# Values gathered and multiplied four steps further behind the rows, in a one-layer hybrid decoder

## The chip, the cores and the metric

The kernel runs on one core of a Trainium2 chip. The metric is device time in microseconds (us); the times of several executions and one profiled execution are given. The engines are PE (TensorE), DVE (VectorE), ACT (ScalarE), POOL (GpSimd) and SP (SyncE); 16 DMA engines move data.

## The reference

One layer runs over 256 prompt tokens and 32 sample tokens (8 sequences of 4): HGRN2 and NSA attention heads, a cross-attention into 256 memory tokens, and a retrieval of experts, each followed by a layer norm. The change touches the retrieval alone:

```python
qh = (x @ w_q).reshape(n, PEER_HEADS, 2, PEER_KEY_DIM)       # 8 heads
s = jnp.einsum('nhcd,hckd->nhck', qh, sub_keys)              # scores of 2 x 128 keys
... top 16 of each half, top 16 of their 256 sums -> 16 experts idx and softmax gates per head
h = gelu(sum_d x[n, d] * peer_u[idx, d])                     # one number per token and expert
y[n] = sum over 8 heads x 16 experts of gate * h * peer_v[idx]
```

So every token gathers 128 rows of `peer_u` and the 128 rows of `peer_v` with the same indices, 4 KB each.

## The kernel before

The prompt part of the layer runs first (matmuls with weights streamed by SP). From about a quarter of the time on, the retrieval runs as a *stream* of numbered steps `n`, and the work of the sample tokens is woven between its steps.

**The stream.** There are 9 groups of `PICK` = 32 steps: 4 groups for each of the two prompt tiles of 128 tokens (two heads at a time), and one for the 32 sample tokens, whose 8 heads fill the 128 partitions. In step `n = 32 g + k`, column `k` of group `g` has one expert for each of 128 partitions.

- POOL gathers the 128 rows of `peer_u` for column `k` into one of 6 row slots (`uslot`), when DVE has freed the slot (`u_free`), and, 32 steps behind, the 128 rows of `peer_v` of column `m = n - 32` into one of 10 value slots, when PE has used it (`v_done`). Both are indirect DMAs of 512 KB. The first ten values are issued early, at n = 12 to 21. The last 24 values may also use the row slots (`value_places`).
- DVE multiplies the row tile with the tokens and sums it into `hcur[:, k]` (line 1251).
- After the 32 columns of group `g`, ACT applies gelu (`gcur`, line 896), DVE multiplies it with the softmax gates `Wg` into `w4` (line 1259, shown as tile w), PE turns `w4` (line 1728), and DVE spreads it into the masked weights `wz` (line 1265). These belong to k = 0, 1, 2 and 3 of the next group.
- PE multiplies four value tiles at a time with `wz` into the two PSUM banks of y (line 1744, a *set*: 16 matmul records), at step `n = m + 37`, after `wz` and the landing of the four; each set adds one to `v_done`.
- The value indices `ETi` are the expert numbers turned by PE (line 1723, k = 8) and cast by DVE (line 1273, k = 10, four casts), since values sit with other partitions than rows.
- The indices and gates of group `g + 1` are found by DVE at k = 4 to 24 of group `g` (`experts`, `gates`); for the last group from k = 12 on, four pieces a step.
- Four steps into the group after groups 3 and 7 (n = 164 and 292) DVE adds y to x (line 1291), frees the banks (`y_free`), and normalises.

**The order.** Every engine runs its own program in order. `peer()` is a generator, one `yield` per step, on DVE, ACT and PE; `Stream.upto(step)` advances it. `SIDE` gives each job of the sample tokens a step (`STEP`), and `pace` runs the stream up to that step before the job is issued. So a wait in a side job holds the stream on that engine, and the other way round. POOL's program is a plain loop over `n` with its side gathers between. Job names used below: `hid` and `cmp` (compression, line 2144 and 2154; steps 42 to 81), `skT` (keys turned, line 2208; 93 to 133, of which the third of each sequence waits for `wk`), `imp`/`impj` (block importance, lines 2233 and 1585; 100 to 131), `pqs` (query projection with weights in `ws`, line 1775; 223 to 228), `pqTs` (line 2402) and `pss` (2408) at 230 and 231.

Of the kernel before, what the change touches and what calls it, by code (L numbers as in the profile page):

```python
# [37 lines left out]
PICK = 32  # L38
# [2 lines left out]
USLOTS, VSLOTS = 6, 10  # L41
VB = 4
V_EARLY = 12


def const_table():
# [124 lines left out]
def score_jobs(u):  # L171
# [36 lines left out]
    ([("x2T", 2, c) for c in range(2)], 221, 221),  # L208
    ([("skeyTs", q) for q in range(4)], 222, 223),
    ([("pqs", c) for c in range(4)], 223, 228), ([("pqTs",), ("pss",)], 230, 231),  # L210
    ([("yfold", c) for c in range(2)], NSTEP + 40, NSTEP + 40),
]

JOBS_A = prompt_jobs()
# [70 lines left out]
def layer_kernel(nc, A, O):  # L285
# [513 lines left out]
    @block.gpsimd  # L799
    def _(pool):  # L800
        def gather(dst, table, index, done):
            return nc.gpsimd.indirect_dma_start(out=dst, out_offset=None, in_=table,  # L802
                                                in_offset=bass.IndirectOffsetOnAxis(ap=index, axis=0)).then_inc(done, 16)

        pages = A["page_table"].rearrange("b j -> (b j)").rearrange("(i q) -> q i", q=16)
        for q in range(16):
            nc.gpsimd.dma_start(pt[8 * q:8 * q + 8, :], pages[q:q + 1, :].to_broadcast([8, 4]), allow_slow_non_contiguous=True).then_inc(s_pt, 16)
        pages = A["page_table"].rearrange("b j -> j b")
        for q in range(8):
            nc.gpsimd.dma_start(ptab[16 * q:16 * q + 16, :], pages[q:q + 1, :].to_broadcast([16, 8]), allow_slow_non_contiguous=True).then_inc(s_pts, 16)  # L810

        pool.wait_ge(s_sgate, 2)
        pool.wait_ge(s_par, 16 * 7)
        for t in range(3):
            n = toks(t)[1]
            gate = Z(t)[0:n, HG:HG + 512].rearrange("p (h e) -> p h e", e=P)
            nc.gpsimd.tensor_tensor(gate, gate, bc(hng[0:n], 1, H), ALU.mult).then_inc(s_gz, 1)  # L817
        pool.wait_ge(s_idx, 2)

        cmp_rows = [A[n][0].rearrange("n (r s) g d -> (n r) (s g d)", s=16) for n in ("cache_k_cmp", "cache_v_cmp")]  # L820
        rk, rv = (A[n][0].rearrange("n (r s) g d -> (n r) (s g d)", s=8) for n in ("cache_k_slc", "cache_v_slc"))

        def cmp_fetch(f):
            if f < 2:
                filled(pool, ("pq", 1, 1))
            else:
                pool.wait_ge(s_sorted, f - 1)
            gather(sub[f % 2][:, :], cmp_rows[f // 4], idx[:, f % 4:f % 4 + 1], s_sub[f % 2])

        def slc_keys(b):  # L830
            if b == 0:
                filled(pool, ("hid", 1, 1, 1))
            if b >= 3:
                filled(pool, ("skT", (b - 3) // 4, (b - 3) % 4, 1))
            gather(slk[:, b % 3, :], rk, sidx[:, b:b + 1], s_slk[b % 3])

        def slc_values(b):
            filled(pool, ("sw", b // 4))
            gather(slv[:, b % 4, :], rv, sidx[:, b:b + 1], s_slv[b % 4])

        def values(m):
            if m % PICK == 0:
                pool.wait_ge(eti_ready, 4 * (m // PICK + 1))
            if m == 0:
                filled(pool, ("mw", 1, 1))
                pool.wait_ge(s_mkout, 32)
            kind, k, _, previous = V_PLACES[m]
            if previous is not None:
                pool.wait_ge(v_done, previous // VB + 1)
            elif kind == "u":  # L850
                pool.wait_ge(u_free, NSTEP - USLOTS + k + 1)
            gather(vbuf(m)[:, :], A["peer_v"][0], ETi[:, m // PICK % 2, m % PICK:m % PICK + 1], vload(m)[0])

        cmp_at = [28, 30] + [STEP["subT", (f - 2) // 4, (f - 2) % 4, 0] + 3 for f in range(2, 8)]
        key_at = [STEP["hid", 1, 1, 1] + 4] * 3 + [STEP["skT", (b - 3) // 4, (b - 3) % 4, 1] + 3 for b in range(3, 8)]
        val_at = [STEP["sw", b // 4] + 3 for b in range(8)]
        for n in range(NSTEP + PICK):
            g, k = n // PICK, n % PICK
            for f in range(8):
                if cmp_at[f] == n:  # L860
                    cmp_fetch(f)
            for b in range(8):
                if key_at[b] == n:
                    slc_keys(b)
            for b in range(8):
                if val_at[b] == n:
                    slc_values(b)
            if n < NSTEP:
                if k == 0:
                    pool.wait_ge(e_ready, 2 * g + 2)  # L870
                if n == 0:
                    filled(pool, ("skeyT", 3))
                    filled(pool, ("mw", 0, 1))
                    filled(pool, ("mv", 1, 1))
                if n >= USLOTS:
                    pool.wait_ge(u_free, n - USLOTS + 1)
                gather(uslot[n % USLOTS][:, :], A["peer_u"][0], Ei[:, g % 2, k:k + 1], s_u[n % USLOTS])
            if V_EARLY <= n < V_EARLY + VSLOTS:
                values(n - V_EARLY)
            if n - PICK >= VSLOTS:  # L880
                values(n - PICK)


    @block.scalar
    def _(act):
        lane[id(act)] = S = Lane(act, act_step)

        def peer():

            for n in range(NSTEP + PICK + 8):  # L890
                g, k = n // PICK, n % PICK
                if k == 0 and 1 <= g <= NGRP:
                    act.wait_ge(u_free, PICK * g)
                    if g >= 2:
                        act.wait_ge(w4_done, g - 1)
                    nc.scalar.activation(gcur[:, :], hcur[:, (g - 1) % 2, :], ACT.Gelu_apprx_tanh).then_inc(gelu_done, 1)
                if k == 22 and g < NGRP - 1:
                    act.wait_ge(s_tmx, g + 2)
                    nc.scalar.activation(texp[:, :, :], texp[:, :, :], ACT.Exp).then_inc(s_texp, 1)
                for t in range(2):  # L900
                    if n == 4 * PICK * (t + 1) + PICK + 4:
                        root3(t, P)
                yield

# [232 lines left out]
            copy_out(act, ("pqs", c), pqs[0:NS, 4 * c:4 * c + 4, :], split(bank(("pqs", c)), P)[0:NS])  # L1137
        copy_out(act, ("pqTs",), pqTs[:, :, :], split(bank(("pqTs",)), NS))
        copy_out(act, ("pss",), scs[:, :, :], split(bank(("pss",)), P))
        stream.upto(NSTEP + PICK + 8)  # L1140
        root3(2, NS)


# [1 line left out]
    def _(dve):  # L1145
# [94 lines left out]
        def peer():  # L1240

            route = None
            for n in range(NSTEP + PICK + 8):
                g, k = n // PICK, n % PICK
                if n < NSTEP:
                    if n == 8 * PICK:
# [5 lines left out]
                                           op0=ALU.mult, op1=ALU.add, accum_out=hcur[:, g % 2, k:k + 1]).then_inc(u_free, 1)  # L1252
                if 1 <= g <= NGRP:
                    o = g - 1
                    if k == 1:
                        dve.wait_ge(gelu_done, o + 1)
                        if o >= 1:
                            dve.wait_ge(wt_full, o)
                        v.tensor_tensor(w4[:, :, :], bc(gcur[:, :], 1, 4), bc(Wg[:, o % 2, :], 1, 4), ALU.mult).then_inc(w4_done, 1)
                    if k == 3:  # L1260
                        dve.wait_ge(wt_full, o + 1)
                        if o >= 2:
                            dve.wait_ge(v_done, 8 * (o - 1))
                        turned = bc(split(psum[:, 2, 128:256], 32), 1, 8)
                        v.tensor_tensor(wz[:, o % 2], turned, bc(C("vmask", 32), 2, 4), ALU.mult).then_inc(wz_done, 1)
                if k == (10 if g else 4) and g < NGRP:
                    dve.wait_ge(et_full, g + 1)
                    if g >= 2:
                        dve.wait_ge(v_done, 8 * (g - 1))
# [14 lines left out]
                    if k == 24:  # L1284
                        gates(g + 1)
                for t in range(2):
                    if n == 4 * PICK * (t + 1) + PICK + 4:
                        dve.wait_ge(v_done, 32 * (t + 1))
                        for c in range(2):
                            x = xt[:, t, GW * c:GW * c + GW]  # L1290
# [404 lines left out]
            mem_sample(u)  # L1695
        residual("mw", 2)
        norm(2, small2[:, 150:170], s_lnvs, s_lnrs, 2, lnps, (s_lnps, 64), s_lns)
        stream.upto(NSTEP + PICK + 8)
        dve.wait_ge(v_done, 72)
        for c in range(2):  # L1700
            V(v.tensor_copy(Y2[:, GW * c:GW * c + GW], psum[:, c, :]), s_ysum, wait=False)
# [8 lines left out]
    def _(pe):  # L1710
        mm, tr = nc.tensor.matmul, nc.tensor.transpose

        def peer():

            for n in range(NSTEP + PICK + 8):
                g, k = n // PICK, n % PICK
                if k == (8 if g else 1) and g < NGRP:
                    pe.wait_ge(e_ready, 2 * g + 2)
                    if g == 0:
                        pe.wait_ge(bank_free[2], USED[2])  # L1720
                    else:
                        pe.wait_ge(eti_ready, 4 * g)
                    tr(psum[:, 2, 0:128], E4[:, :, :].rearrange("p a k -> p (a k)"), ident).then_inc(et_full, 1)
                if k == 2 and 1 <= g <= NGRP:
                    pe.wait_ge(w4_done, g)
                    if g >= 2:
                        pe.wait_ge(wz_done, g - 1)
                    tr(psum[:, 2, 128:256], w4[:, :, :].rearrange("p a k -> p (a k)"), ident).then_inc(wt_full, 1)
                m = n - PICK - 5
                if m >= 0 and m % VB == 0 and m < NSTEP:  # L1730
                    o, i = m // PICK, m % PICK // VB
                    t, first, last = o // 4, o % 4 == 0 and i == 0, (o % 4 == 3 or o == 8) and i == 7
# [674 lines left out]
            for q in range(4):  # L2407
                ins = mm(o[32 * q:32 * q + 32, P * m:P * m + P], pqTs[:, 4 * q + m, :], skTs[:, 4 * q + m, :], start=True, stop=True)
        done(ins, ("pss",))
        stream.upto(NSTEP + PICK + 8)  # L2410
        for c in range(2):
            o = begin(("yfold", c))
            pe.wait_ge(s_ysum, 2)
# [34 lines left out]
```

## Time and profile before

| | us |
|---|---|
| Median of 3 executions | 1432.84 (1431.02 to 1452.64) |
| The profiled execution, its own time | 1426.98 |
| Its span, first to last instruction | 1425.2 |
| Busy: PE / DVE / ACT / POOL | 914.2 / 719.7 / 215.6 / 668.5 |

The profile is of one execution. Its page gives busy times by engine, the span in 40 slices, the DMA queues, the chain that ended last and groups of instructions; the trace behind it is asked by stretch, line or tile. Busy time counts what the engine executes; an indirect DMA on POOL counts for the time in which POOL makes it, not for the transfer. "idle before" is the idle time of the engine ahead of an instruction, with what ended it; "issue" is an end that the profile cannot name, "remote" one by a signal without a known sender.

### The profile page before, as it was taken

How to read it: one execution, taken by the hardware profiler on the slowest of the kernel's cores; microseconds unless marked ns; L12 is line 12 of the kernel's file. 1: busy time of each engine (PE TensorE's matmuls, PEld its weight loads, DVE VectorE, ACT ScalarE, POOL GpSimd, SP SyncE). 2: the span in 40 equal slices, each digit the busy share in tenths (PEclk: the TensorE clock that was granted, in tenths of full speed). 3: DMA queues.
4: the chain of work that ended last, by engine and by line, in shares of the span. 5: the costliest groups of instructions: out<-in, count | busy, mean ns of one | idle time of the engine just before them, and what ended most of it. 6: DMA issues, size and time to landing. Idle time of an engine off the chain costs nothing.

```text
span 1425.2 us, 12790 instructions
## 1 busy us (share of the span) xinstructions
PE 914.2 (64%) x4511; PEld 453.7 (32%) x4511; DVE 719.7 (50%) x1810; ACT 215.6 (15%) x408; POOL 668.5 (47%) x631
## 2 busy tenths in 40 slices
PE   7998879988877765668245445666364566323344
PEld 5655643445343543445112212122131121000000
DVE  1232863022696763575555574466565453664432
ACT  1213330011121313200110210021121011000000
POOL 3001000000177675575756775456675454776772
PEclk9999999999999978887677667787678788656667
DMA  7765123532399999797979999999999999989995
GB/s 240 192 204 148 48 80 118 178 118 89 126 352 408 355 411 331 302 389 283 402 279 352 369 368 321 370 411 411 415 410 405 405 393 394 363 311 363 380 370 210
DMA packets 146271, 430.10 MB, mean 302 GB/s; under 512 B 26048, under 2 KB 33664, under 8 KB 143008
## 3 DMA queue, kind: packets, MB, share of 16 engines
q0 software_dynamic: 87168, 318.82, 58.2%
q1 hardware_dynamic: 59040, 110.46, 22.7%
q8 instruction: 37, 0.61, 0.2%
q14 instruction: 26, 0.21, 0.0%
HBM read 422.31 MB, written 6.52 MB: 301 GB/s over the span
## 4 chain that ended last, share of the span: by engine, by line
PE 34%; DMA 22%; POOL 14%; DVE 12%; issue 12%; another core or an unknown queue 4%; ACT 2%; SPq 0%; DVEq 0%; ACTq 0%; POOLq 0%
PE banks L1796 15%; DMA v<-in_peer_v,ETi 7%; POOL u L802 7%; DMA u<-in_peer_u,Ei 7%; POOL v L802 6%; PE banks L1744 4%; DVE u L1251 3%; DMA out<-sstate 3%; PE banks L1803 2%; PE banks L1775 2%; DMA wbuf<-in_w_in 2%; DMA ws<-in_w_out 2%; DMA ws<-in_peer_w_q 1%; PE banks L2348 1%
## 5 line engine op out<-in xcount | busy, mean ns | idle before, releaser
L802 POOL DMA_INDIRECT u<-in_peer_u,Ei x288 | 314.1, 1091 | 434.7 <-DVE E L1230 246.4
L1251 DVE CUSTOM_DVE_ANT_0 u<-u,xt 128x1024 f32<-128x1024 f32 x288 | 350.1, 1224 | 274.4 <-DMA u<-in_peer_u,Ei 241.5
L1744 PE MATMUL banks<-v,wz 128*32 128x512 f32 x1104 | 211.3, 879 | 234.1 <-DMA v<-in_peer_v,ETi 200.1
L802 POOL DMA_INDIRECT v<-in_peer_v,ETi x276 | 297.1, 1076 | 128.7 <-issue 79.2
L1744 PEld LDWEIGHTS banks<-v,wz 128*32 128x32 f32 x1104 | 42.0, 139 | 344.6 <-issue 337.6
L2144 PE MATMUL banks<-subT,w1s 128*128 128x252 f32 x256 | 59.5, 390 | 5.6 <-issue 5.5
L1796 PE MATMUL banks<-wbuf,x2T 128*128 128x512 f32 x128 | 58.4, 610 | 5.8 <-issue 2.7
L817 POOL TENSOR_TENSOR z<-z,par 128x512 f32<-128x512 f32 x2 | 2.5, 1270 | 122.6 <-ACT zs L943 122.6
L2144 PEld LDWEIGHTS banks<-subT,w1s 128*128 128x128 f32 x256 | 50.0, 198 | 18.5 <-issue 12.5
L1796 PE MATMUL banks<-wbuf,memT 128*128 128x512 f32 x128 | 55.5, 593 | 0.0
L1796 PE MATMUL banks<-wbuf,xT 128*128 128x512 f32 (+1 forms) x128 | 51.4, 561 | 2.7 <-DMA wbuf<-in_w_in 2.7
L1775 PE MATMUL banks<-ws,mixTs 128*32 128x512 f32 x64 | 29.9, 625 | 11.3 <-DMA ws<-in_w_out 11.3
L1796 PEld LDWEIGHTS banks<-wbuf,x2T 128*128 128x128 f32 x128 | 24.6, 198 | 34.9 <-issue 34.9
L1775 PE MATMUL banks<-ws,x2Ts 128*32 128x512 f32 x64 | 30.3, 632 | 7.8 <-DMA ws<-in_peer_w_q 7.8
L1155 DVE SCALAR_TENSOR_TENSOR xt<-xt,banks 128x512 f32<-128x512 f32 (+1 forms) x12 | 8.2, 684 | 51.9 <-PE banks L1796 37.1
L1796 PEld LDWEIGHTS banks<-wbuf,xT 128*128 128x128 f32 x128 | 24.7, 194 | 29.0 <-issue 24.3
L1796 PE MATMUL banks<-wbuf,mixT 128*128 128x512 f32 x64 | 29.8, 627 | 6.0 <-issue 6.0
L1796 PEld LDWEIGHTS banks<-wbuf,memT 128*128 128x128 f32 x128 | 24.2, 190 | 29.4 <-issue 29.2
L1803 PE MATMUL banks<-xT,wbuf 128*128 128x288 f32 x128 | 31.6, 408 | 0.0
L1796 PE MATMUL banks<-wbuf,mixTm 128*128 128x512 f32 x64 | 29.1, 614 | 0.7 <-issue 0.7
L1796 PE MATMUL banks<-wbuf,x1T 128*128 128x512 f32 x64 | 27.9, 593 | 1.0 <-ACT mqT L486 1.0
L2364 PE MATMUL banks<-mcv,PTm 128*32 128x512 f32 x64 | 11.8, 905 | 23.4 <-DMA mcv<-in_cache_mem_v 23.4
(436 smaller groups left out, 1308.1 us busy)
## 6 DMA issues: line engine op xcount, KB each, us to landing
wbuf<-in_w_in SPq DMA_DIRECT2D x4, 2048.0 KB, 7.7
wbuf<-in_peer_w_q SPq DMA_DIRECT2D x4, 2048.0 KB, 7.8
mck<-in_cache_mem_k SPq DMA_DIRECT2D x8, 1024.0 KB, 13.9
mcv<-in_cache_mem_v SPq DMA_DIRECT2D x8, 1024.0 KB
ws<-in_peer_w_q SPq DMA_DIRECT2D x4, 2048.0 KB
u<-in_peer_u,Ei POOLq DMA_INDIRECT x288
v<-in_peer_v,ETi POOLq DMA_INDIRECT x276
wbuf<-in_w_mem_k SPq DMA_DIRECT2D x2, 2048.0 KB
```

Source lines behind the costliest of these rows:

```text
L802: return nc.gpsimd.indirect_dma_start(out=dst, out_offset=None, in_=table, in_offset=bass.IndirectOffsetOnAxis(ap=index, axis=0)).then_inc ...
L817: nc.gpsimd.tensor_tensor(gate, gate, bc(hng[0:n], 1, H), ALU.mult).then_inc(s_gz, 1)
L1155: release(dve, v.scalar_tensor_tensor(out=x, in0=x, scalar=ALPHA, in1=bank((name, t, c))[0:n], op0=ALU.mult, op1=ALU.add), (name, t, c), w ...
L1251: v.tensor_tensor_reduce(out=uslot[n % USLOTS][:, :], in0=uslot[n % USLOTS][:, :], in1=xt[:, g // 4, :], scale=1.0, scalar=0.0, op0=ALU.mu ...
L1744: ins = mm(psum[32 * j:32 * j + 32, c, :], wz[:, o % 2, i, j, :], vbuf(m + j)[:, GW * c:GW * c + GW], start=first, stop=last)
L1775: ins = mm(banks[c][0:NS, :], xs[:, 4 * i + k, 0:NS], wside[i][:, k, GW * c:GW * c + GW], start=(i + k == 0), stop=(i == 1 and k == 3))
L1796: ins = mm(o[0:n, 0:w], xs[:, k, t0:t0 + n], wt[:, k, 0:w], start=(k == 0), stop=(k == KC - 1))
L1803: ins = mm(o[:, 0:n], wt[:, k, cols:cols + P], xs[:, k, 0:n], start=(k == 0), stop=(k == KC - 1))
L2144: ins = mm(split(o[:, 0:4 * NCB], NCB), w1s[:, n, :], part, start=(n == 0), stop=(n == 15))
L2348: ins = mm(o[32 * b:32 * b + 32, 0:256], qpm[:, b, c, :], KTm[:, b, c, :], start=(c == 0), stop=(c == KC - 1))
L2364: ins = mm(o[r, :], PTm[:, i, r], mcv[:, b, i, GW * k:GW * k + GW], start=(i == 0), stop=(i == 1))
```

## The change

The distance between a row gather and the value gather of the same column becomes `V_LAG` = 36 steps (before: 32), and that to the PE set becomes `Y_LAG` = 41 (before: 37). The loops end at `LAST` = 332 (before 328), POOL's at 324 (before 320). The early values stay at n = 12 to 21. The steps after a group move:

| step k within the next group | before | after |
|---|---|---|
| gelu on ACT | 0 | 2 |
| `w4` on DVE | 1 | 4 |
| `w4` turned on PE | 2 | 6 |
| `wz` on DVE | 3 | 7 |
| first set of the group on PE | 5 | 9 |
| indices turned on PE | 8 | 12 |
| `ETi` cast on DVE | 10 | 16 |
| y added to x, norm (groups 3, 7) | 4 | 8 |

PE's two transposes, which write two parts of the same PSUM bank, get one wait more each: the indices wait for `wz_done` of the group before, and `w4` waits for `eti_ready` of the group before.

```diff
+V_LAG = PICK + 4
+Y_LAG = V_LAG + 5
+LAST = NSTEP + Y_LAG + 3
@@ POOL
-        for n in range(NSTEP + PICK):
+        for n in range(NSTEP + V_LAG):
...
-            if n - PICK >= VSLOTS:
-                values(n - PICK)
+            if n - V_LAG >= VSLOTS:
+                values(n - V_LAG)
@@ ACT
-                if k == 0 and 1 <= g <= NGRP:
+                if k == 2 and 1 <= g <= NGRP:
                     act.wait_ge(u_free, PICK * g)
...
-                    if n == 4 * PICK * (t + 1) + PICK + 4:
+                    if n == 4 * PICK * (t + 1) + Y_LAG - 1:
                         root3(t, P)
@@ DVE
-                    if k == 1:
+                    if k == 4:
                         dve.wait_ge(gelu_done, o + 1)
...
-                    if k == 3:
+                    if k == 7:
                         dve.wait_ge(wt_full, o + 1)
...
-                if k == (10 if g else 4) and g < NGRP:
+                if k == (16 if g else 4) and g < NGRP:
                     dve.wait_ge(et_full, g + 1)
@@ PE
-                if k == (8 if g else 1) and g < NGRP:
+                if k == (12 if g else 1) and g < NGRP:
                     pe.wait_ge(e_ready, 2 * g + 2)
+                    if g >= 1:
+                        pe.wait_ge(wz_done, g)
...
-                if k == 2 and 1 <= g <= NGRP:
+                if k == 6 and 1 <= g <= NGRP:
                     pe.wait_ge(w4_done, g)
+                    pe.wait_ge(eti_ready, 4 * g)
...
-                m = n - PICK - 5
+                m = n - Y_LAG
```

## Rows read from the trace of the kernel before

**Rows 1.** Windows, by stretch: busy of each engine (instructions), granted clock, DMA share, GB/s

```profile
core 0: us, PE busy (x) PEld busy (x) DVE busy (x) ACT busy (x) POOL busy (x), PEclk, DMA share, GB/s
387.00:1413.00 1026.00, 569.35 (x3013) 254.46 (x3011) 574.06 (x1452) 139.08 (x231) 651.46 (x600) 0.75 0.96 368
...
1030.00:1155.00 125.00, 63.26 (x348) 23.61 (x348) 69.82 (x204) 14.36 (x26) 67.67 (x65) 0.75 1.03 407
```

**Rows 2.** Groups by line, 387 to 1413 us: busy, mean ns, idle before, releasers

```profile
L1251 DVE CUSTOM_DVE_ANT_0 u<-u,xt 128x1024 f32<-128x1024 f32 x288 | 350.1, 1224 | 274.4 <-DMA u<-in_peer_u,Ei 241.5 <-issue 20.6 <-remote 10.3
L802 POOL DMA_INDIRECT v<-in_peer_v,ETi x276 | 297.1, 1076 | 128.7 <-issue 79.2 <-PE banks L1744 44.9 <-remote 4.5
```

**Rows 3.** Tiles w, wz and ETi: durations (min/median/max), and idle time before them

```profile
L1259 DVE TENSOR_TENSOR w<-gcur,Wg x9: 285/289/317, 468.7 to 1363.7; 128x128 f32<-128x128 f32 x9
  ACT gcur L896: 3.0, 2
L1265 DVE TENSOR_TENSOR wz<-banks,cst x9: 1214/1220/1226, 472.0 to 1368.7; 128x1024 f32<-128x1024 f32 x9
  PE banks L1728: 5.4, 2
  remote: 5.1, 1
L1273 DVE CAST ETi<-banks x36: 173/186/198, 399.8 to 1304.0; 32x32 int32<-32x32 f32 x36
```

**Rows 4.** Timeline at n = 32: gelu and w after the first group

```profile
467.19 1.28 ACT L896 ACT_TABLE_LOAD   x1
468.75 0.29 DVE L1259 TENSOR_TENSOR w<-gcur,Wg 128x128 f32<-128x128 f32 x1 [2.73 <-ACT gcur L896]
```

**Rows 5.** Timeline from n = 102 and n = 230: PE behind its DMA waits

```profile
716.36 1.94 PE L2208 MATMUL banks<-cst,wk 128*128 128x128 f32 x8 [24.77 <-DMA wk<-in_cache_k_win]
722.08 0.18 DVE L1585 COPY small<-banks 128x17 f32<-128x17 f32 x1 [12.07 <-PE banks L2233]
...
1200.92 1.18 PE L2402 MATMUL banks<-cst,pqs 32*128 32x32 f32 x16
```

**Rows 6.** Windows: values' first shared steps, and DVE's heaviest steps

```profile
480.00:506.00 26.00, 20.62 (x108) 15.17 (x100) 21.81 (x74) 6.89 (x9) 20.68 (x18) 0.91 1.02 404
...
1236.00:1256.00 20.00, 3.64 (x16) 0.68 (x16) 19.45 (x49) 1.51 (x2) 13.46 (x11) 0.65 0.73 254
```

**Rows 7.** Timeline of the tail: last row gather, values, last set

```profile
1356.07 0.94 POOL L802 DMA_INDIRECT u<-in_peer_u,Ei  x1 [0.30 <-issue]
...
1368.90 0.94 POOL L802 DMA_INDIRECT v<-in_peer_v,ETi  x1 [2.21 <-PE banks L1744]
...
1379.10 0.94 POOL L802 DMA_INDIRECT v<-in_peer_v,ETi  x1 [0.30 <-issue]
1380.35 0.94 POOL L802 DMA_INDIRECT v<-in_peer_v,ETi  x1 [0.30 <-issue]
...
1394.65 0.94 POOL L802 DMA_INDIRECT u<-in_peer_v,ETi  x1 [3.41 <-remote]
...
1403.36 0.94 POOL L802 DMA_INDIRECT v<-in_peer_v,ETi  x1 [0.30 <-PE banks L1744]
```

**Rows 8.** Timelines: other values that waited for PE near a group's start

```profile
596.39 0.94 POOL L802 DMA_INDIRECT v<-in_peer_v,ETi  x1 [9.95 <-PE banks L1744]
...
958.83 1.31 POOL L802 DMA_INDIRECT v<-in_peer_v,ETi  x1 [1.28 <-PE banks L1744]
...
1201.31 0.94 POOL L802 DMA_INDIRECT v<-in_peer_v,ETi  x1 [9.41 <-PE banks L1744]
```

**Rows 9.** Timeline at n = 64 to 69: what PE and DVE did meanwhile

```profile
573.14 0.27 PE L1728 MATMUL banks<-cst,w 128*128 128x128 f32 x1
581.99 1.23 DVE L1265 TENSOR_TENSOR wz<-banks,cst 128x1024 f32<-128x1024 f32 x1 [5.08 <-remote]
592.55 0.68 DVE L1674 TENSOR_TENSOR vcS<-banks,par 63x512 f32<-63x512 f32 x1 [7.60 <-PE banks L2154]
```

More of the change, by code:

```diff
@@ L210 @@
     ([("pqs", c) for c in range(4)], 223, 228), ([("pqTs",), ("pss",)], 230, 231),
-    ([("yfold", c) for c in range(2)], NSTEP + 40, NSTEP + 40),
+    ([("yfold", c) for c in range(2)], LAST, LAST),
 ]
@@ L888, in peer @@
         def peer():
-            for n in range(NSTEP + PICK + 8):
+            for n in range(LAST):
                 g, k = n // PICK, n % PICK
-                if k == 0 and 1 <= g <= NGRP:
+                if k == 2 and 1 <= g <= NGRP:
                     act.wait_ge(u_free, PICK * g)
@@ L1139, in _ @@
         copy_out(act, ("pss",), scs[:, :, :], split(bank(("pss",)), P))
-        stream.upto(NSTEP + PICK + 8)
+        stream.upto(LAST)
         root3(2, NS)
@@ L1242, in peer @@
             route = None
-            for n in range(NSTEP + PICK + 8):
+            for n in range(LAST):
                 g, k = n // PICK, n % PICK
@@ L1286, in peer @@
                 for t in range(2):
-                    if n == 4 * PICK * (t + 1) + PICK + 4:
+                    if n == 4 * PICK * (t + 1) + Y_LAG - 1:
                         dve.wait_ge(v_done, 32 * (t + 1))
@@ L1697, in _ @@
         norm(2, small2[:, 150:170], s_lnvs, s_lnrs, 2, lnps, (s_lnps, 64), s_lns)
-        stream.upto(NSTEP + PICK + 8)
+        stream.upto(LAST)
         dve.wait_ge(v_done, 72)
@@ L1713, in peer @@
         def peer():
-            for n in range(NSTEP + PICK + 8):
+            for n in range(LAST):
                 g, k = n // PICK, n % PICK
-                if k == (8 if g else 1) and g < NGRP:
+                if k == (12 if g else 1) and g < NGRP:
                     pe.wait_ge(e_ready, 2 * g + 2)
+                    if g >= 1:
+                        pe.wait_ge(wz_done, g)
                     if g == 0:
@@ L2409, in _ @@
         done(ins, ("pss",))
-        stream.upto(NSTEP + PICK + 8)
+        stream.upto(LAST)
         for c in range(2):
```

## The prediction

> **What bounds the kernel.** I read the windows by stretch first, because the change lives in one stretch: from the first row gather to the last set, 387 to 1413 us. There the DMA engines are 0.96 busy, PE 569, DVE 574 and POOL 651 of 1026 us [rows 1]. The groups of instructions say the same from the engines' side: DVE waits 241.5 us for rows that have not landed, against 1224 ns of work per row [rows 2]. So the stage is paced by the gathers: by the DMA engines where side transfers share them (share 1.03 at 407 GB/s), and nearly as much by POOL, one gather every 1.25 us, in the plain part (from 1379.10 to 1380.35) [rows 1, 7]. The question for each edit is therefore whether it keeps the DMA engines busier, not whether it relieves DVE, ACT or PE. The busy share leaves 0.04 x 1026 = 41 us of idle DMA time in the stage; it is the most that any rearrangement with the same bytes could win if 1.00 were full, somewhat more against 1.03 (0.07 x 1026 = 72 us).
>
> **The lag itself.** No gather, matmul or byte is added. Ten value slots and six row slots stay. POOL's value gather and PE's set keep their distance of five steps, and the value of loop step n still waits for the set of PE step n - 5 or so. A value slot is thus freed at the same PE step as before; only the columns have other numbers. What changes is where the values meet the rows:
>
> - At the start, n = 42 to 45 carry no value. Four gathers of 0.524 MB at the 404 GB/s of that stretch [rows 6] are 4 x 1.30 = 5.2 us less. If POOL or a side job bounds these steps instead, the gain is 0; 5.2 is the far end, since the DMA share there is 1.02.
> - At the end, 36 values follow the last row instead of 32. Four more at POOL's pace are 4 x 1.25 = +5.0 us. By the tail's own mean, (1403.36 - 1356.07) / 33 = 1.43 us a value with its waits [rows 7], it is +5.7.
>
> I take -5.2 and +5.2: nothing. The ends are -0.2 and +5.7. The tail's other waits (2.21 us for a set, 3.41 us with no named end [rows 7]) hang on the order of values and sets, which moves as a whole, so they stay.
>
> **The steps between groups.** The chain is gelu, `w4`, the transpose, `wz`. Distances: gelu to `w4` grows from one step to two, and `w4` stands five steps rather than two behind the last row; `w4` to transpose from one to two; transpose to `wz` stays one; `wz` to the first set stays two. What DVE now waits for in it is in the rows: 3.0 us for gelu in two places, 5.4 us for the transpose in two, 5.1 us once with a signal of unknown sender, 13.5 us in all [rows 3]. The change can remove the 3.0 and some of the rest. What they are worth is read from their cover: DVE is up to six rows ahead of a starved POOL, at two gathers of 1.25 us a step that is 15 us, and no single wait exceeds 5.1 [rows 3, 7]. At n = 64 the 5.08 us wait even runs into a wait of 7.60 us for the compression (line 2154, side step 69) that the change leaves alone; DVE would just come there sooner [rows 9]. I take 0; bounds -13.5 and 0.
>
> Of the 3.0 us, 2.73 lie at n = 32, where a table load of 1.28 us stands before gelu [rows 4]. The Trainium skill (ScalarE: Activation LUTs, What ACT_TABLE_LOAD costs) puts a switch of tables at about 2.66 us with its drain, 1.38 more than the load's row; an estimate by that page is that the gelu hidden by the new distance would be worth up to 1.4 us more in that one place. The trace has no separate drain after the load: w follows the load's end by 0.28 us.
>
> **Moved behind other work.** `w4` is now turned at PE step 6. At two boundaries this is behind a PE wait that it preceded. At n = 102 PE stands 24.77 us for `wk`; the transpose would come some 3 to 5 us after 716.4, DVE waits in step 103, and adds its `wz` of 1.22 us ahead of the copies that now start at 722.08; before, DVE stood there anyway, 12.07 us [rows 3, 5]. At n = 230 PE works on `pqs` until about 1199 and on `pqTs` from 1200.92; the transpose follows at 1200.92 + 1.18 = 1202.1, and DVE, in step 231 by then, waits for it an estimated 1.5 us and adds 1.22 of `wz`: 2.7 [rows 3, 5]. At n = 70 `wz` comes in the backlog after the 7.60 us wait: 1.22 us. Queued behind DVE's wait are the next row products, and behind these POOL's row slots, with the 15 us of cover as above. Together 1.2 + 1.2 + 2.7 = 5.1 us at most, 0 at least; I take +1.
>
> `ETi` moves to k = 16. Its four casts are 4 x 0.186 = 0.74 us [rows 3]. In most groups DVE has room. In group 7, k = 12 to 20, the last experts are found at four pieces a step, and DVE is 19.45 of 20 us busy while the DMA share falls to 0.73 [rows 6]: there DVE is the bound and 0.74 us reach the end. Against it, POOL needs `ETi` only at k = 4 of the next group, 20 steps later. +0.7 (0 to 0.7). The two waits added on PE name work that DVE did five steps (`wz`) or 22 steps (`ETi`) earlier: 0. The y norms keep their distance to their last set: 0.
>
> **The sum.** 0 + 0 + 1 + 0.7 = +1.7 us on the execution's own 1427.0 gives 1428.7. The three runs have a median 5.9 above that execution, with the lowest 4.0 above. As I cannot resolve 2 us, I put the median at 1433, the median before.
>
> **Rivals.**
>
> *The values' waits at the boundaries go (faster).* POOL stood 44.9 us for PE's sets [rows 2]. Four of these stand on the tenth value of a group or beside it, where the first set had to be done: 9.95, 1.28, 9.41 and, in the tail, 2.21, together 22.9 us [rows 7, 8]. If `wz` is late in before and early after, all four go: 1432.8 - 22.9 = 1410, and with DVE's 13.5 also on the bound 1396. Against it: at 596.39 PE had been in the compression, at 1201.31 in `pqs`, both side work that stays [rows 5, 9]. Chance 0.17, a third of it beyond 2%.
>
> *DVE's wait for the late transpose empties the row slots (slower).* If the transpose at k = 6 stands behind side work of PE for more than the 15 us of cover, DVE stops, the six row slots stay full, and POOL and the DMA engines stop. The place is n = 96 to 103, with PE standing 24.77 us for `wk` [rows 5]: a stop of 24.8 - 15 = 9.8 us there, and if the same befell the `hid` and `pqs` boundaries at the 9.95 and 9.41 us of their value waits [rows 8], 29.2 us: 1462. One alone gives 1443. Chance 0.13, a third of it beyond 2%.
>
> *The tail is not paid back.* If steps 42 to 45 give nothing and the tail costs 5.7: 1432.8 + 5.7 + 1.7 = 1440. Chance 0.15.
>
> *The change does nothing that a run can show*, the forecast: 0.55.
>
> **Chances and range.** About 2% is what a measurement of this kernel can tell from no change. Faster beyond it (under 1404): 0.06, from the first rival. Slower beyond it (over 1461): 0.05, from the second. Within: 0.89. The forecast's own range is 1426 to 1440. For 8 in 10 I reach to the four boundary waits on the one side, 1411, and past one stopped boundary with the tail unpaid on the other (1443 + 6): 1449.
>
> **What the profile after would show.** If I am right: DMA share of the stage near 0.96 and GB/s near 368; no wait for gelu before w; waits before wz of the same order, no longer at n = 64 but where PE is in side work; between the last row gather and the last value gather 36 x 1.25 to 37 x 1.43, some 50 to 53 us instead of 47.3; and the last row gather some 5 us earlier than 1356.07. Values that wait for PE stand at the same side jobs (compression, `pqs`), under numbers four lower. I would be wrong if the DMA share rose to 0.98 or more with the boundary waits gone (first rival), or if waits of over 10 us before wz stood next to POOL waiting for DVE's rows (second).

## The result, and the profile after

| | before | after |
|---|---|---|
| Median of 19 executions each, us | 1427.92 (1414.91 to 1452.64) | 1437.04 (1428.59 to 1450.82) |
| Ratio | 1 | 1.0067 (95%: 1.0036 to 1.0097) |
| Profiled execution, own time | 1426.98 | 1430.0 |
| Busy PE / DVE / ACT / POOL | 914.2 / 719.7 / 215.6 / 668.5 | 927.8 / 719.0 / 215.5 / 673.4 |

The change costs 0.7%, within 2% and yet more than nothing, since the interval lies above 1. The kernel before is at 1427.92 over 19 executions, a little below the three on which the forecast of 1433 stood. The ratios here and below leave out executions in a second, slower state of the chip, so they can differ by some tenths of a per cent from the ratio of the medians.

First the stage as a whole in the kernel after, as in [rows 1]: start and end, length, busy time of PE, PEld, DVE, ACT and POOL with their instructions, clock, DMA share, GB/s.

```profile
core 0: us, PE busy (x) PEld busy (x) DVE busy (x) ACT busy (x) POOL busy (x), PEclk, DMA share, GB/s
387.00:1416.00 1029.00, 577.72 (x3013) 254.63 (x3011) 574.28 (x1458) 138.98 (x231) 656.33 (x600) 0.74 0.96 366
```

The stage is 3 us longer, with 2 GB/s less and the same DMA share: it is still paced by gathers. The groups by line, kernel after (busy, mean ns | idle before, releasers), against [rows 2]:

```profile
L1254 DVE CUSTOM_DVE_ANT_0 u<-u,xt 128x1024 f32<-128x1024 f32 x288 | 349.8, 1223 | 281.4 <-DMA u<-in_peer_u,Ei 237.1 <-issue 34.7 <-remote 5.3
L805 POOL DMA_INDIRECT v<-in_peer_v,ETi x276 | 307.7, 1115 | 128.6 <-issue 78.9 <-PE banks L1750 44.1 <-remote 5.6
L1750 PE MATMUL banks<-v,wz 128*32 128x512 f32 x1104 | 217.6, 884 | 265.6 <-DMA v<-in_peer_v,ETi 206.1 <-issue 37.3 <-DVE wz L1268 12.6
```

POOL's values wait for PE as long as before (44.1 against 44.9). The last number has grown: PE's sets wait 12.6 us for `wz`, where they waited 5.8 us in the kernel before. The wait that the rest of this text turns on is not in it, because the profile books that one as "issue". The tiles w and wz of the kernel after, with what their engine waited for and, for wz, who waited for it (total us, times):

```profile
L1262 DVE TENSOR_TENSOR w<-gcur,Wg x9: 281/289/293, 473.2 to 1361.5; 128x128 f32<-128x128 f32 x9
  ACT gcur L899: 15.8, 4
...
L1268 DVE TENSOR_TENSOR wz<-banks,cst x9: 1219/1224/1225, 486.3 to 1373.1; 128x1024 f32<-128x1024 f32 x9
  PE banks L1734: 20.7, 2
...
  PE banks L1750: 12.6, 3
```

Against [rows 3], the wait for gelu has grown from 3.0 to 15.8 us and that for the transpose from 5.4 to 20.7. The first `wz` stands at 486.3 instead of 472.0, four steps or 14.3 us later. The timeline of the kernel after at the first boundary (start, length, instruction, idle before it with its releaser):

```profile
471.61 1.28 ACT L899 ACT_TABLE_LOAD   x1
472.90 0.23 ACT L899 ACTIVATE gcur<-hcur 128x32 f32<-128x32 f32 x1
473.16 0.29 DVE L1262 TENSOR_TENSOR w<-gcur,Wg 128x128 f32<-128x128 f32 x1 [0.30 <-ACT gcur L899]
...
480.93 1.22 DVE L1254 CUSTOM_DVE_ANT_0 u<-u,xt 128x1024 f32<-128x1024 f32 x1 [6.88 <-DMA u<-in_peer_u,Ei]
...
486.35 1.23 DVE L1268 TENSOR_TENSOR wz<-banks,cst 128x1024 f32<-128x1024 f32 x1
487.67 3.59 PE L1750 MATMUL banks<-v,wz 128*32 128x512 f32 x16 [8.13 <-issue]
491.19 13.87 PE L2150 MATMUL banks<-subT,w1s 128*128 128x252 f32 x64
...
498.30 0.47 ACT L1057 ACTIVATE hid<-banks,par 128x252 f32<-128x252 f32 x1 [17.32 <-PE banks L2150]
...
505.47 1.89 ACT L1049 COPY subg<-sub 128x2048 f32<-128x2048 f32 x1
...
507.63 1.20 POOL L805 DMA_INDIRECT sub<-in_cache_v_cmp,idx  x1 [8.75 <-ACT subg L1049]
```

The row product at 480.93 is that of n = 37. POOL gathers this row at 471.58, right behind a refill of `sub` at 470.34 for which it had waited 5.40 us, and DVE then waits 6.88 us for the row. In the kernel before `wz` stood in front of this wait, at k = 3; at k = 7 it stands behind it, so nearly half of the 14.3 us is a wait of DVE and not work.

PE reaches the set of step 41 some 8 us before `wz` is written; the profile books 8.13 us as "issue", but the set begins 0.09 us after `wz` ends (486.35 + 1.23 = 487.58). Right behind that set in PE's order stand steps 42 and 43, the compression's 64 matmuls for `hid` (line 2150). They begin at 491.19. ACT copies the next `sub` only behind `hid`, and POOL, which runs in order, waits 8.75 us to refill `sub` while rows and values queue behind. The same places in the kernel before:

```profile
478.80 1.92 PE L1744 MATMUL banks<-v,wz 128*32 128x512 f32 x16
480.65 13.87 PE L2144 MATMUL banks<-subT,w1s 128*128 128x252 f32 x64
...
501.94 1.43 POOL L802 DMA_INDIRECT sub<-in_cache_v_cmp,idx  x1 [0.30 <-issue]
```

There step 41 carried the group's second set, with a `wz` written 5.6 us earlier. What POOL's stand means for the gathers shows in the same 10 us of both profiles, first before, then after:

```profile
498.90:508.90 10.00, 5.23 (x32) 2.71 (x28) 9.69 (x30) 3.86 (x5) 7.87 (x8) 0.67 1.03 413
```

```profile
498.90:508.90 10.00, 9.46 (x57) 6.70 (x57) 2.87 (x9) 2.32 (x3) 1.20 (x1) 1.00 0.38 129
```

The DMA engines are 1.03 busy before and 0.38 after, which is an estimated (1.03 - 0.38) x 10 = 6.5 us of DMA time lost. The stretches from the gather of row 32 to that of row 64, first before, then after:

```profile
456.00:558.30 102.30, 72.48 (x378) 46.91 (x376) 62.38 (x147) 31.65 (x42) 68.63 (x59) 0.87 0.97 367
```

```profile
456.60:561.30 104.70, 71.29 (x366) 46.28 (x365) 62.09 (x147) 32.11 (x43) 60.69 (x55) 0.84 0.90 337
```

In this stretch the DMA share falls from 0.97 to 0.90, though the values that left it (four gathers, 5.2 us) should have made it shorter. At the other boundaries and in the tail, kernel after:

```profile
592.79 0.47 ACT L1057 ACTIVATE hid<-banks,par 128x252 f32<-128x252 f32 x1 [32.31 <-remote]
593.16 0.22 ACT L899 ACTIVATE gcur<-hcur 128x32 f32<-128x32 f32 x1
593.41 0.29 DVE L1262 TENSOR_TENSOR w<-gcur,Wg 128x128 f32<-128x128 f32 x1 [9.82 <-ACT gcur L899]
...
600.87 0.94 POOL L805 DMA_INDIRECT v<-in_peer_v,ETi  x1 [11.51 <-PE banks L1750]
...
720.32 1.22 DVE L1268 TENSOR_TENSOR wz<-banks,cst 128x1024 f32<-128x1024 f32 x1 [9.37 <-PE banks L1734]
...
1198.93 1.26 POOL L805 DMA_INDIRECT v<-in_peer_v,ETi  x1 [7.46 <-PE banks L1750]
...
1353.76 0.94 POOL L805 DMA_INDIRECT u<-in_peer_u,Ei  x1 [0.30 <-issue]
...
1373.09 1.23 DVE L1268 TENSOR_TENSOR wz<-banks,cst 128x1024 f32<-128x1024 f32 x1 [11.30 <-PE banks L1734]
...
1407.84 0.94 POOL L805 DMA_INDIRECT v<-in_peer_v,ETi  x1 [0.30 <-issue]
```

The last row is gathered 2.3 us earlier than before (1353.76 against 1356.07), and the tail from it to the last value takes 54.1 us instead of 47.3 [rows 7].

### The profile page after: what moved, and what is told of

It is laid out like the page before. It is cut to its first block, busy times and chain, and to the rows that moved or that the text cites. A ratio compares the mean times of both kernels' runs of the same rounds, so it can differ in the third digit from the quotient of the medians.

```text
span 1428.2 us, 12791 instructions
## 1 busy us (share of the span) xinstructions
PE 927.8 (65%) x4511; PEld 458.5 (32%) x4511; DVE 719.0 (50%) x1810; ACT 215.5 (15%) x408; POOL 673.4 (47%) x631
## 4 chain that ended last, share of the span: by engine, by line
PE 40%; DMA 18%; POOL 14%; issue 12%; DVE 8%; another core or an unknown queue 4%; ACT 3%; SPq 0%; DVEq 0%; ACTq 0%; POOLq 0%
PE banks L1802 16%; POOL v L805 7%; POOL u L805 6%; DMA u<-in_peer_u,Ei 6%; DMA v<-in_peer_v,ETi 6%; PE banks L1750 5%; PE banks L2150 3%; PE banks L1809 2%; DMA out<-sstate 2%; PE banks L1781 2%; PE banks L2284 2%; DMA ws<-in_w_out 2%; DVE u L1254 1%; DMA ws<-in_peer_w_q 1%
## 5 line engine op out<-in xcount | busy, mean ns | idle before, releaser
L805 POOL DMA_INDIRECT u<-in_peer_u,Ei x288 | 308.8, 1072 | 430.3 <-DVE E L1233 248.5
L1750 PE MATMUL banks<-v,wz 128*32 128x512 f32 x1104 | 217.6, 884 | 265.6 <-DMA v<-in_peer_v,ETi 206.1
L805 POOL DMA_INDIRECT v<-in_peer_v,ETi x276 | 307.7, 1115 | 128.6 <-issue 78.9
L2150 PE MATMUL banks<-subT,w1s 128*128 128x252 f32 x256 | 61.4, 393 | 10.9 <-issue 10.8
L2150 PEld LDWEIGHTS banks<-subT,w1s 128*128 128x128 f32 x256 | 50.0, 197 | 26.0 <-issue 20.4
L1809 PEld LDWEIGHTS banks<-xT,wbuf 128*128 128x128 f32 x128 | 24.2, 190 | 8.2 <-issue 1.7
```

What stands on the lines that cost most here:

```text
L1750: ins = mm(psum[32 * j:32 * j + 32, c, :], wz[:, o % 2, i, j, :], vbuf(m + j)[:, GW * c:GW * c + GW], start=first, stop=last)
L1809: ins = mm(o[:, 0:n], wt[:, k, cols:cols + P], xs[:, k, 0:n], start=(k == 0), stop=(k == KC - 1))
L2150: ins = mm(split(o[:, 0:4 * NCB], NCB), w1s[:, n, :], part, start=(n == 0), stop=(n == 15))
```

## The experiments

All kernels here compute the whole reference. Each time is a median of 12 executions, beside 35 of the kernel before on the same chip. Diffs are against the kernel after unless said otherwise.

**Once more, and the lag alone.** The first run is the kernel after again. The second keeps the lag of 36 and 41 steps and puts all steps within a group back where they were; in the order of the diff these are gelu, `w4`, `wz`, `ETi`, E turned and `w4` turned:

```diff
-                if k == 2 and 1 <= g <= NGRP:
+                if k == 0 and 1 <= g <= NGRP:
...
-                    if k == 4:
+                    if k == 1:
...
-                    if k == 7:
+                    if k == 3:
...
-                if k == (16 if g else 4) and g < NGRP:
+                if k == (10 if g else 4) and g < NGRP:
...
-                if k == (12 if g else 1) and g < NGRP:
+                if k == (8 if g else 1) and g < NGRP:
...
-                if k == 6 and 1 <= g <= NGRP:
+                if k == 2 and 1 <= g <= NGRP:
```

> The changed kernel once more, as the measure for the runs beside it. Both theories (lag: the four values that leave the start come back in the tail and the start does not pay for them; steps: the gelu and the transpose of w, moved to k = 2 and 6, stand behind side work and DVE waits for them 15.8 + 20.7 us instead of 3.0 + 10.5) expect 1.004 to 1.010 of before.

> Values 36 and sets 41 steps behind the rows as in the changed kernel, but gelu, w, transpose, wz, indices and ETi at the steps of before (0, 1, 2, 3, 8, 10). Lag theory: as the changed kernel, 1.005 to 1.008, with about 54 us from the last row gather to the last value gather. Steps theory: 1.000 (0.998 to 1.003), with DVE's waits for gelu and for the transpose back at 3 and 5 to 10 us.

Measured: the kernel after 1427.49 against 1423.72, ratio 1.0053 (1.0009 to 1.0096); the lag alone 1414.51, ratio 1.0000 (0.9958 to 1.0042). The median of the lag alone even lies 0.6% below that of the kernel before beside it. So the lag costs nothing that can be seen, and the steps within a group carry the loss. Its profile has the tail at 51.5 us. And at the first boundary, lag alone:

```profile
476.42 1.92 PE L1750 MATMUL banks<-v,wz 128*32 128x512 f32 x16
478.28 13.87 PE L2150 MATMUL banks<-subT,w1s 128*128 128x252 f32 x64
...
494.71 1.37 POOL L805 DMA_INDIRECT sub<-in_cache_v_cmp,idx  x1 [1.02 <-ACT subg L1049]
```

The set does not wait, `hid` starts 23.5 us after the gather of row 32 (34.6 in the kernel after), and POOL's wait is 1.02 instead of 8.75 us.

**Gelu put back.** Only gelu returns to k = 0.

```diff
-                if k == 2 and 1 <= g <= NGRP:
+                if k == 0 and 1 <= g <= NGRP:
```

> The changed kernel with gelu alone back at k = 0 on ACT; everything else as changed. Lag theory: as the changed kernel, 1.005 to 1.008. Steps theory, with gelu as its part: DVE's 15.8 us of waiting for gelu fall to 3 us or less and the ratio to 1.002 to 1.005; if the transpose is its part, the gelu wait goes and the time stays.

Measured: 1429.35, ratio 1.0077 (1.0034 to 1.0120). The tile w of this kernel:

```profile
L1262 DVE TENSOR_TENSOR w<-gcur,Wg x9: 282/286/293, 480.1 to 1371.1; 128x128 f32<-128x128 f32 x9
its engine sat idle before it (us, times) until:
  issue: 0.3, 1
```

DVE's 15.8 us of waits for gelu are gone and the time has not moved by anything that the intervals show: the waits were hidden, and gelu isn't the cause. This was the third result that the expectation allowed for, with the transpose or `wz` as the part that counts.

**The shorter lag at first, the longer one later.** The steps are those of the lag alone; the lag is 32 up to value 160 and 36 from there, so that the four steps without a value lie at n = 192 to 195, where the DMA engines are full. The first y norm moves back to n = 164 with its last set (not shown).

```diff
+HOLE = 160
...
-            if n - V_LAG >= VSLOTS:
+            if VSLOTS <= n - PICK < HOLE:
+                values(n - PICK)
+            if n - V_LAG >= HOLE:
                 values(n - V_LAG)
...
-                m = n - Y_LAG
-                if m >= 0 and m % VB == 0 and m < NSTEP:
+                m = n - Y_LAG if n - Y_LAG >= HOLE else n - PICK - 5
+                if m >= 0 and m % VB == 0 and m < NSTEP and (m < HOLE or n - Y_LAG >= HOLE):
```

> As the kernel with the lag alone, but the four steps without a value lie at n = 192 to 195, where the DMA engines are 1.03 busy, instead of 42 to 45; values before number 160 stay 32 steps behind. Lag theory: the hole is worth 4 x 1.3 us there, so 3 to 5 us less than with the lag alone, near 1.000 to 1.003. Steps theory: no difference from the lag alone, both 1.000.

Measured: 1426.63, ratio 1.0055 (1.0005 to 1.0105). That is above the lag alone, not below it: the steps without values bring nothing where the DMA engines are fullest. Its profile has a wait of 6.9 us at the same refill of `sub`, although its steps are the old ones; why this kernel is slower I can't say from it. No more than 1.003 had been expected here on either theory, so both missed, and the question stays open.

**New steps at the first boundary only, and old ones there only.** Two kernels that together split the steps by place: the one is the lag alone with the steps 2, 4, 6, 7 at n = 32, the other is the kernel after with 0, 1, 2, 3 there. For gelu, first in the one (against the lag alone) and then in the other (against the kernel after):

```diff
-                if k == 0 and 1 <= g <= NGRP:
+                if k == (2 if g == 1 else 0) and 1 <= g <= NGRP:
...
-                if k == 2 and 1 <= g <= NGRP:
+                if k == (0 if g == 1 else 2) and 1 <= g <= NGRP:
```

(and so on for `w4`, its turning and `wz`).

> The lag alone (which measured 1.000), but at the first boundary, n = 32 to 39, the steps of the change (gelu 2, w 4, transpose 6, wz 7). First-boundary theory: the set at n = 41 stands on PE just ahead of hid (step 42) and waits 8 us for wz, hid and POOL's gather of sub come late; it alone brings the loss, 1.004 to 1.008, and 84 to 86 us between the row gathers 40 and 64 instead of 72. Rival, all boundaries: each costs about a ninth to a fourth, so 1.000 to 1.002 here, with the same 72 to 77 us.

> The changed kernel, but at the first boundary the steps of before (0, 1, 2, 3). First-boundary theory: 1.000 to 1.002, and 72 to 77 us between the row gathers 40 and 64. Rival, all boundaries: still 1.004 to 1.006, PE's waits ahead of the first sets of the groups 3, 4 and 7 at 6 to 11 us each as in the changed kernel.

Measured, before at 1421.62: new at the first boundary only 1429.76, ratio 1.0089 (1.0055 to 1.0123); old there only 1420.69, ratio 1.0011 (0.9977 to 1.0046). The two ran side by side on one chip and their medians are 9 us apart, so the one boundary carries the whole loss as far as can be measured. First the one, then the other:

```profile
493.70 3.11 PE L1750 MATMUL banks<-v,wz 128*32 128x512 f32 x16
496.74 13.87 PE L2150 MATMUL banks<-subT,w1s 128*128 128x252 f32 x64
...
513.17 1.20 POOL L805 DMA_INDIRECT sub<-in_cache_v_cmp,idx  x1 [8.69 <-ACT subg L1049]
```

```profile
481.54 13.87 PE L2150 MATMUL banks<-subT,w1s 128*128 128x252 f32 x64
...
498.19 0.94 POOL L805 DMA_INDIRECT sub<-in_cache_v_cmp,idx  x1 [0.31 <-issue]
```

The kernel with the old steps there keeps the new ones at the seven other boundaries and in the tail, with 19.9 us of waits before w:

```profile
L1262 DVE TENSOR_TENSOR w<-gcur,Wg x9: 283/286/293, 467.9 to 1352.7; 128x128 f32<-128x128 f32 x9
  ACT gcur L899: 19.9, 4
```

and waits of 10.6, 5.9 and 8.0 us of PE ahead of first sets. They cost nothing that the timing shows. From the gather of row 40 to that of row 64 the two take 81.8 and 76.8 us, where the expectations had 84 to 86 and 72 to 77.

**A lag of 40.** The kernel after with four more steps.

```diff
-V_LAG = PICK + 4
+V_LAG = PICK + 8
```

> The changed kernel with another four steps of lag for values and sets (40 and 45), steps otherwise as changed: the first set of a group stands six steps behind wz instead of two. If PE's wait for wz is what costs, PE's waits ahead of first sets (38 us in nine places) fall below 15 us and the ratio to 0.998 to 1.003. If the lag costs (tail of four more values at 1.25 to 1.43 us): 1.009 to 1.012.

Measured: 1428.35, ratio 1.0054 (1.0014 to 1.0094). The set of step 41 no longer exists, `hid` starts 25.3 us after the gather of row 32 (24.6 before, 34.6 after) and POOL waits 1.33 us for `sub`. The stretch to row 64 is 91.1 us, with four values fewer in it than in the kernel after. The tail is 59.5 us, from 1352.14 to the last value at 1411.67. The expectation had 0.998 to 1.003 if PE's wait for `wz` is what costs, and 1.009 to 1.012 if the lag does, and 1.0054 is neither. A short first stretch paid for in the tail would explain it, but no run separates the two.

**The indices alone.** The kernel before with E turned at k = 12 and `ETi` at k = 16.

```diff
-                if k == (8 if g else 1) and g < NGRP:
+                if k == (12 if g else 1) and g < NGRP:
...
-                if k == (10 if g else 4) and g < NGRP:
+                if k == (16 if g else 4) and g < NGRP:
```

> The kernel before with the indices turned at k = 12 and cast at k = 16 (one wait not added). If the casts' 0.7 us in group 7 is all: 1.000 to 1.001. If the later indices hold anything up: 1.003 or more, with an idle time before the casts or a value gather waiting for ETi.

Measured: 1422.95, ratio 1.0020 (0.9982 to 1.0057), no idle time before the casts. The forecast of 0.7 us lies within this; the run shows no more than that the cost is small.

**The first set moved behind `hid`.** The kernel after, with the set of step 41 at step 44, so that PE does `hid` while `wz` is late.

```diff
-                m = n - Y_LAG
+                m = {Y_LAG: -1, Y_LAG + 3: 0}.get(n, n - Y_LAG)
```

> The changed kernel with one thing moved: PE's first set (values 0 to 3) from step 41, just ahead of hid (42, 43), to step 44, just behind it; wz stays at k = 7. If PE's wait for wz ahead of hid is the cause: hid starts 21 to 27 us after row gather 32 instead of 32 to 35, and the ratio falls to 0.998 to 1.003. If the moved steps cost by something else (DVE's rows, the gelu, the transpose behind the turned sub tiles): 1.005 to 1.009 as the changed kernel.

Measured: 1435.19 against 1425.02, ratio 1.0051 (1.0005 to 1.0098).

```profile
479.53 15.55 PE L2150 MATMUL banks<-subT,w1s 128*128 128x252 f32 x64 [3.27 <-DMA w2s<-in_cmp_v_w]
...
495.12 1.92 PE L1750 MATMUL banks<-v,wz 128*32 128x512 f32 x16
...
497.35 0.94 POOL L805 DMA_INDIRECT v<-in_peer_v,ETi  x1 [9.96 <-PE banks L1750]
```

`hid` starts 22.9 us after row 32 and POOL doesn't wait at `sub` (0.3). It waits 9.96 us for the slot of value 10 instead, and the window is as long as in the kernel after, with the same DMA share:

```profile
453.00:556.40 103.40, 73.87 (x361) 48.88 (x360) 62.31 (x149) 31.00 (x41) 59.86 (x55) 0.83 0.89 340
```

The set and the compression both need PE by then. Whichever comes second, POOL stands 9 to 10 us. The expectation had made this a test: with `hid` back at 21 to 27 us the ratio should have fallen to 1.003 or less. It did not, so PE's wait ahead of `hid` is not the cause by itself. That the wait at the value took its place is a reading made after the result.

**Halfway.** The kernel after with the steps 1, 2, 4, 5 at the first boundary.

```diff
-                if k == 2 and 1 <= g <= NGRP:
+                if k == (1 if g == 1 else 2) and 1 <= g <= NGRP:
...
-                    if k == 4:
+                    if k == (2 if o == 0 else 4):
...
-                    if k == 7:
+                    if k == (5 if o == 0 else 7):
...
-                if k == 6 and 1 <= g <= NGRP:
+                if k == (4 if g == 1 else 6) and 1 <= g <= NGRP:
```

> The changed kernel with the first boundary half way: gelu 1, w 2, transpose 4, wz 5 instead of 2, 4, 6, 7 (before: 0, 1, 2, 3). PE's wait is for DVE to come to wz, two steps of about 2.5 to 4 us earlier: hid starts 26 to 30 us after row gather 32, ratio 1.001 to 1.005. If the cause is not a wait that shortens with the step, the ratio is either 1.000 or 1.006 and over.

Measured: 1434.68, ratio 1.0093 (1.0056 to 1.0130).

```profile
481.03 3.50 PE L1750 MATMUL banks<-v,wz 128*32 128x512 f32 x16 [3.64 <-issue]
...
500.97 1.20 POOL L805 DMA_INDIRECT sub<-in_cache_v_cmp,idx  x1 [4.54 <-ACT subg L1049]
```

Its waits are half as long (3.64 and 4.54 us), as the mechanism wants. Its time does not follow: it should have come out between the two (1.001 to 1.005 was expected) and lies as high as the new steps in full. So the length of this one wait of POOL does not give the loss in proportion.

**The refill of `sub` three steps later.** If POOL's wait in order is what costs, then moving refills that wait should help. In the kernel before, and then in the lag alone:

```diff
-        cmp_at = [28, 30] + [STEP["subT", (f - 2) // 4, (f - 2) % 4, 0] + 3 for f in range(2, 8)]
+        cmp_at = [28, 30] + [STEP["subT", (f - 2) // 4, (f - 2) % 4, 0] + 3 + 3 * (f % 2 == 0) for f in range(2, 8)]
```

> The kernel before, with POOL's gathers of sub number 2, 4 and 6 three steps later in its program (40, 52, 64 instead of 37, 49, 61). The second link of the theory is that POOL stands at these gathers for ACT's copies while the DMA engines run dry (15.9 us in two waits). If so, it goes on with rows and values there: waits at sub below 6 us in all, ratio 0.994 to 0.999. If sub itself is what the side work needs next, the loss moves to PE and the ratio is 1.000 to 1.004.

> The lag alone with old steps (1.000) and sub's gathers three steps later. If the four value-free steps 42 to 45 were wasted because POOL ran into its wait at sub, they now pay: 0.990 to 0.997, below the kernel before with sub later. If not, as that kernel, or 1.000.

Measured: in the kernel before 1425.62 against 1425.02, ratio 0.9947 (0.9895 to 1.0000), medians equal, so nothing proved; with the longer lag 1417.72, ratio 0.9929 (0.9890 to 0.9969), the lowest ratio of all kernels here, with its whole interval below the kernel before and so below the kernel after. POOL's waits for ACT's copy of `sub`, in the second of them:

```profile
L805 POOL DMA_INDIRECT sub<-in_cache_v_cmp,idx x4: 937/942/942, 505.0 to 552.8; - x4
  ACT subg L1049: 3.4, 1
```

That is 3.4 us, against 15.9 in the kernel before, 21.8 in the kernel after and 7.1 in the lag alone. But it is 15.6 in the kernel with the old steps at the first boundary, which is no slower than before, and 13.4 in the one with new steps only there, which is: the total of these waits does not order the kernels either.

**All of POOL's waits in the first stretch.** POOL has two other waits between the gathers of rows 32 and 64. With later refills it stands for PE at a value instead, 12.9 us in the kernel before and 11.6 with the longer lag, so little is won. And in the kernel after it waits four times for a row slot that DVE has not freed, 7.0 us, in the steps around `wz`; the kernel before has none of that, the lag alone 2.8 us, the other kernels with the full new steps 6.4 to 10.8. With the old steps at the first boundary only it is 4.8 us, and halfway as much. Added up over every wait above 0.31 us that the profile doesn't book as "issue", one profile each:

| POOL's waits, row 32 to row 64 | us |
|---|---|
| no slower than before: before, lag alone, old steps there only, indices alone, `sub` later, lag and `sub` later | 16, 10, 20, 12, 20, 18 |
| slower: after, once more, new steps there only, gelu back, behind `hid`, halfway, lag of 40 | 30, 25, 24, 29, 29, 21, 23 |
| slower, lag changed at value 160 | 11 |

So the total of all waits parts the kernels where that of `sub` did not, with one exception, and halfway (21.3) lies just above the border (20.4). This fits a cost in POOL's stand and doesn't prove it: the groups were formed after the fact, and single profiles scatter.

## Why the prediction was right, and where it was not

The size was right: 1437 lies in 1411 to 1449 and within 2%. In part that is luck: 1433 stood on three executions of the kernel before, and its median over 19 is 5 us lower. The sum said +1.7 us, and the medians moved by 9. The profiled execution moved by +3.0 us, but single executions scatter by 10 us and more, so that agreement is luck too. The sum's own steps tell more.

**The lag itself, 0: right.** The lag alone is at 1.0000. The tail is 51.5 us there, and 50.9 to 53.6 in eight other profiles at that lag, against 50 to 53 forecast; the kernel after's first profile has 54.1. (The forecast's "36 x 1.25" is 45; its 50 to 53 is near 47.3 plus the 5.0 to 5.7 us of four more values.) In the kernel after the start gave less than the 5.2 us taken: the last row is 2.3 us earlier, not 5. With the old steps there, the stretch from row 32 to row 64 is 89.7 and 97.2 us at the lag of 36, and 102.3, 95.6 and 93.3 at that of 32, about 3.6 us in the mean, which is within the scatter.

**DMA share near 0.96 and GB/s near 368: right** (0.96, 366).

**The steps between groups, 0 with bounds -13.5 and 0: here the prediction failed.** Two sentences of it did:

- "The change can remove the 3.0": the wait for gelu rose to 15.8 us. More distance after the last row also means a later place in ACT's order. At n = 66 gelu stands behind `hid` (592.79, then 593.16), and DVE waits 9.82 us. Putting gelu back took the waits away and no time, so the value of 0 held for this part, and the mechanism did not. The Trainium skill (ScalarE: Activation LUTs, What ACT_TABLE_LOAD costs) gives a switch of tables a drain of about 1.38 us beside the load of 1.28 us. The trace of the kernel after agrees on the load and shows no drain: the load ends at 472.89 and gelu starts at 472.90.
- "`wz` to the first set stays two" was true in steps, and I stopped there. I asked what queues behind DVE's wait, and not what queues behind PE's wait for `wz`. Four steps later on DVE were 14.3 us, 6.88 of them a wait for the row behind a refill of `sub`. PE, which runs its own steps ahead of DVE's, was through with the work before step 41 by 479.54 and stood there for 8.13 us. What stands right behind is the compression.

**Moved behind other work, +1 (0 to 5.1): the term that was mis-sized.** It listed n = 70, 102 and 230 and left out n = 39 to 43. At n = 102 it was right: `w4` is turned at 720.01, within 3 to 5 us of 716.4, and DVE's 9.37 us there lie within the 12.07 that it had stood before [rows 5]. At n = 231 the 1.5 us did not come: only two waits before wz are for PE, 9.37 and the tail's 11.30. These cost nothing that can be seen, since the kernel that keeps the new steps there is at 1.0011 (0.9977 to 1.0046). The first boundary, not in the list, measured 1.0089 - 1.0000 = 0.0089, or 12.7 us, put in alone (two chips, each beside the kernel before), and 1.0067 - 1.0011 = 0.0056, or 8 us, taken out alone. In the profiles, the stretch from row 32 to row 64 is 99.4 to 104.7 us in four executions with the new steps, mean 102.0, and 89.7 to 102.3 in five with the old ones, mean 95.6: 6.4 us. (These leave out the kernels with `sub` later, at 103.3 and 94.3, and the ones with the set behind `hid`, at 103.3, and halfway, at 98.6.) In the kernel after the DMA engines lost an estimated 6.5 us at that one stand of POOL. The 102.3 is the profile on which the prediction stood, a long instance of the old steps.

**`ETi` +0.7, the added waits 0:** nothing in the runs speaks against them; 1.0020 (0.9982 to 1.0057) can't resolve them.

**The rivals.** The boundary values' waits did not go: 11.51 and 7.46 us where 9.95 and 9.41 had been [rows 8], under the column numbers four lower. The second rival had the right kind of mechanism (a late step of the chain empties what POOL feeds) on the wrong engine and at the wrong boundary: mainly not DVE's six row slots, but PE's order and the one `sub` buffer. POOL did wait for row slots too, 7.0 us in all at the first boundary. The unpaid tail (1440) gave nearly the measured time for a reason that the lag alone disproves.

**What is shown and what stays open.** Shown: the steps cost and the lag of 36 doesn't; the first boundary carries the cost; there `wz` is late, PE waits, POOL stands 9 to 10 us whichever way the set and `hid` are ordered, and during the stand in the kernel after the DMA share falls to 0.38. Argued only: that POOL's stand is itself the loss. Against it stand the halfway kernel, which has half the wait and the full loss, the kernel with the lag changing at value 160, which is slow with the old steps, and the lag of 40, which has a wait of 1.33 us and is slow as well. Not run: the kernel after with only the refill at n = 37 moved, which would tell whether the wait ahead of row 37 makes `wz` late, and the steps of `w4`, its turning and `wz` each alone. That later refills of `sub` add anything to the lag alone isn't shown either: the two ran on different chips, and by the medians they stand at 1417.72/1425.02 = 0.995 and 1414.51/1423.72 = 0.994 of the kernel before.

## What to carry to other kernels

When a hand-off is moved in an in-order pipeline, look on each engine at what stands right behind the instruction that waits for it, and follow that to the engine which paces the kernel; a distance kept in steps is not kept in time if the two sides run their steps at different times. A wait is probably cheap where the work behind it has slots in reserve and dear where it is a single buffer that POOL refills in order. Look at each boundary by itself: of those that are alike in the code, one cost and the others together cost nothing that could be measured. A wait's length in a profile doesn't price it; putting the step back at one place does.

## What the runs showed that was not expected

- In the kernel before, the transpose at n = 66 is recorded at 573.14 for 0.27 us, and DVE's wait for it ends at 581.99, 8.6 us after its end, with the releaser "remote" [rows 9]. In between PE runs the compression's matmuls. Whether the signal or the record is off stayed open.
- The first set behind a late `wz` takes 3.11 to 3.59 us (new steps and halfway) for the 16 matmuls that take 1.92 as the set of step 41 in before and in the lag alone. The granted clock explains it: in the kernel after it is 0.52 from 487.7 to 491.2, its lower level (1.2 GHz), after PE had stood for 8.13 us, and 1.00 (2.4 GHz) from 491.3 on. The same holds behind a wait for values: the set at 507.30 in the kernel before takes 3.64 us at 0.50, behind 4.77 us of waiting.
- The same kernel's stretch from row 32 to row 64 differs by some us from one execution to another (104.7 and 100.3 us in two of the kernel after), about half of what the change itself does. One profile shows where a wait is, not what it is worth.
